# Weights laid out tile by tile, an earlier copy-out in the state update, and an opening on half of the tokens

## The edit

The host lays every large weight out so that each tile that one load brings is contiguous for each of the 128 partitions; a load then reads one run per partition. In the order of the state update, the step that copies the transposed output out of bank 4 ("epi4") stands ahead of the step that adds up the state and the output ("fin1"). The opening transposes four rows, runs the first group's blocks on the first 512 tokens, and transposes rows 4 to 7 between those matmuls. The first up load waits for row 1 where it waited for row 5, the second gate load for row 6 where it waited for row 7.

```diff
+FGROUPS = [(0, 2)] + [(3 * g - 1, 3) for g in range(1, 14)] + [(41, 2)]
+DROWS = [(0, 11), (11, 11), (22, 11), (33, 10)]
+COLS = lambda n: [(0, 16, c * 512, 512) for c in range(n)]
+WTILES = {"w_in": COLS(12) + [(0, 16, 6144, 16)], "w_out": COLS(4), "w_mq": COLS(1), "w_mkv": COLS(2), "w_mo": [(0, 4, 0, 2048)]}
+for _n in ("ffn1_wg", "ffn1_wu", "ffn2_wg", "ffn2_wu"):
+    WTILES[_n] = [(0, 16, f * 128, k * 128) for f, k in FGROUPS]
+for _n in ("ffn1_wd", "ffn2_wd"):
+    WTILES[_n] = [(f, k, db * 512, 512) for db in range(4) for f, k in DROWS]
+WSIZE = {n: sum(k * c for _, k, _, c in v) for n, v in WTILES.items()}
+def lay_tiles(a, tiles):
+    out = []
+    for r, k, c, nc in tiles:
+        out.append(a[r * 128:(r + k) * 128, c:c + nc].reshape(k, 128, nc).transpose(1, 0, 2).reshape(128, k * nc))
+    return np.concatenate(out, axis=1)
...
-    def pool_w(self, e, key, b, n, src, ncols, after):
+    def pool_w(self, e, key, b, src, after):
 
         e.wait_all(after)
-        t = self.wview(b, n, ncols, src.shape[0] // 128)
-        e.dma_start(out=t, in_=src.rearrange("(c p) f -> p c f", p=128)).then_inc(*self.sig("ld_w%d" % b).mark(*key))
+        e.dma_start(out=self.Wa[:, b * 2048:b * 2048 + src.shape[1]], in_=src).then_inc(*self.sig("ld_w%d" % b).mark(*key))
+
+    def wtile(self, name, i, c0=0, c1=None):
+
+        sizes = [k * nc for _, k, _, nc in WTILES[name]]
+        nc = WTILES[name][i][3]
+        a = sum(sizes[:i])
+        return self.w[name][:, a + c0 * nc:a + (sizes[i] if c1 is None else c1 * nc)]
...
+        for tb in range(4):
+            self.act_sq0(e, tb)
             if tb:
-                self.act_rowT(e, ("A1", tb - 1), self.XT, (tb - 1) * 128, [], 2 * ((tb - 1) % 4))
+                self.act_rowT(e, ("A1", tb - 1), self.XT, (tb - 1) * 128, [], 2 * (tb - 1))
+        self.act_rowT(e, ("A1", 3), self.XT, 384, [], 6)
+        self.act_sq0(e, 4)
+        self.act_sq0(e, 5)
+        self.act_silu(e, 1, 0, 0, [self.V.at("pw2")])
+        self.act_rowT(e, ("A1", 4), self.XT, 512, [], 4)
+        self.act_sq0(e, 6)
+        self.act_silu(e, 1, 0, 1, [self.V.at("pw2")])
+        self.act_rowT(e, ("A1", 5), self.XT, 640, [], 6)
+        self.act_sq0(e, 7)
+        self.act_rowT(e, ("A1", 6), self.XT, 768, [], 4)
+        self.act_rowT(e, ("A1", 7), self.XT, 896, [], 6)
...
+    def act_sq0(self, e, tb):
+        e.wait_ge(*self.sig("ld_x%d" % tb).at(0))
+        if tb >= 4:
+            e.wait_ge(*self.V.at("xn", "A1", tb - 4))
+        e.activation(out=self.junk0, in_=self.xr[tb], func=AF.Square, scale=D ** -0.5, accum_out=self.ssh[tb % 4]
+                     ).then_inc(*self.A.mark("sqh", "A1", tb))
+        e.wait_ge(*self.A.at("sqh", "A1", tb))
+        self.act_rsqrt(e, self.rsh[tb % 4], self.ssh[tb % 4], 1.0, "rsh", "A1", tb)
+
     def dve_start(self, e):
...
+        for tb in range(4):
+            self.dve_xn0(e, tb)
             if tb:
-                self.dve_rowT(e, ("A1", tb - 1), self.XT, (tb - 1) * 128, [], 2 * ((tb - 1) % 4))
+                self.dve_rowT(e, ("A1", tb - 1), self.XT, (tb - 1) * 128, [], 2 * (tb - 1))
+        self.dve_rowT(e, ("A1", 3), self.XT, 384, [], 6)
+        self.dve_xn0(e, 4)
+        self.dve_xn0(e, 5)
         e.wait_ge(*self.P.at("pwT"))
         e.tensor_copy(out=self.pw2[:], in_=self.ps[7][:, 0:88]).then_inc(*self.V.mark("pw2"))
+        self.dve_ht(e, 1, 0, 0, [])
+        self.dve_rowT(e, ("A1", 4), self.XT, 512, [], 4)
+        self.dve_xn0(e, 6)
+        self.dve_ht(e, 1, 0, 1, [])
+        self.dve_rowT(e, ("A1", 5), self.XT, 640, [], 6)
+        self.dve_xn0(e, 7)
+        self.dve_rowT(e, ("A1", 6), self.XT, 768, [], 4)
+        self.dve_rowT(e, ("A1", 7), self.XT, 896, [], 6)
...
+    def order(self, n, h, i):
+
+        if (n, h) == (1, 0) and i < 4:
+            return i % 2, i // 2
+        return i // 2, i % 2
+
+    def pe_open(self, e):
+        rows = {(0, "up"): (), (1, "gate"): (4,), (1, "up"): (5, 6, 7)}
+        for i in range(4):
+            fc, t2 = self.order(1, 0, i)
+            for b, pb, name, wk in ((0, 0, "gate", "g"), (3, 2, "up", "u")):
+                W = self.wview(b, 3, 256, 16)
+                e.wait_ge(*self.w_at(b, wk, 1, 0, 0))
+                e.wait_all(self.bank[pb + i % 2])
+                for kc in range(16):
+                    self.xt_wait(e, "A1", kc, range(4 * t2, 4 * t2 + 4))
+                    ins = e.matmul(self.ps[pb + i % 2], W[:, kc, fc * 128:(fc + 1) * 128], self.XT[:, kc, t2 * 512:(t2 + 1) * 512],
+                                   kc == 0, kc == 15)
+                ins.then_inc(*self.P.mark(name, 1, 0, fc, t2))
+                if (i, name) == (0, "up"):
+                    self.pe_pwT(e)
+                for tb in rows.get((i, name), ()):
+                    self.pe_rowT(e, ("A1", tb), self.xn0[tb % 2], 4 + 2 * (tb % 2))
+            self.bank[i % 2] = [self.A.at("silu", 1, 0, fc, t2)]
+            self.bank[2 + i % 2] = [self.V.at("ht", 1, 0, fc, t2)]
 
...
             yield "yield", 0
+            if g == 1 and c > 0:
+                yield "epi4", c - 1
             if g % 2:
                 yield "fin1", (c, g // 2)
-            if g == 1 and c > 0:
-                yield "epi4", c - 1
...
-        self.pool_ffn(e, 1, 0, 0, [[[], x(5)], [x(7), x(7)]])
+        self.pool_ffn(e, 1, 0, 0, [[[], x(1)], [x(6), x(7)]])
```

More of the change, by code:

```diff
@@ L199, in __init__ @@
         self.selc = ext("selc", [16, NSEL])
-        self.w = {n: ext(n, WSHAPES[n]) for n in WNAMES}
+        self.w = {n: ext(n, [128, WSIZE[n]] if n in WTILES else WSHAPES[n]) for n in WNAMES}
         self.out = nc.dram_tensor("out", [S, D], F32, kind="ExternalOutput").ap()
@@ L262, in alloc @@
         self.xr = [self.big(11264 + 4096 * i, 2048, F32) for i in range(8)]
-        self.xn0 = [self.xn, self.big(0, 2048, BF16)]
-        self.junk0 = self.big(2048, 2048, BF16)
+        self.xn0 = [self.xn, self.big(4096, 2048, BF16)]
+        self.junk0 = self.big(6144, 2048, BF16)
         self.lay_inproj()
@@ L358, in act_start @@
                         ).then_inc(*self.sig("ld_bc").mark(i))
[L359 to L367, removed]
-            if tb:
-                self.act_rowT(e, ("A1", tb - 1), self.XT, (tb - 1) * 128, [], 2 * ((tb - 1) % 4))
+        for tb in range(4):
+            self.act_sq0(e, tb)
+            if tb:
+                self.act_rowT(e, ("A1", tb - 1), self.XT, (tb - 1) * 128, [], 2 * (tb - 1))
[10 more added lines that the diff above has]
+        self.act_rowT(e, ("A1", 7), self.XT, 896, [], 6)
         e.wait_ge(*self.sig("ld_bc").at(2))
@@ L373, in act_start @@
         e.mul(out=self.bc16[:, 16:32], in_=self.bc16[:, 16:32], mul=-1.0).then_inc(*self.A.mark("aneg"))
-    def dve_start(self, e):
[L376 to L384, removed]
+    def act_sq0(self, e, tb):
[6 more added lines that the diff above has]
+        self.act_rsqrt(e, self.rsh[tb % 4], self.ssh[tb % 4], 1.0, "rsh", "A1", tb)
@@ L385, in dve_start, with dve_xn0 @@
+    def dve_xn0(self, e, tb):
+        e.wait_ge(*self.A.at("rsh", "A1", tb))
+        if tb == 0:
+            e.wait_ge(*self.sig("ld_wp0").at(0))
+        if tb >= 2:
+            e.wait_ge(*self.P.at("xT", "A1", tb - 2, 1))
+        e.stt(out=self.xn0[tb % 2], in0=self.xr[tb], scalar=self.rsh[tb % 4], in1=self.wpr, op0=ALU.mult, op1=ALU.mult
+              ).then_inc(*self.V.mark("xn", "A1", tb))
+    def dve_start(self, e):
+        for tb in range(4):
+            self.dve_xn0(e, tb)
             if tb:
-                self.dve_rowT(e, ("A1", tb - 1), self.XT, (tb - 1) * 128, [], 2 * ((tb - 1) % 4))
+                self.dve_rowT(e, ("A1", tb - 1), self.XT, (tb - 1) * 128, [], 2 * (tb - 1))
+        self.dve_rowT(e, ("A1", 3), self.XT, 384, [], 6)
+        self.dve_xn0(e, 4)
+        self.dve_xn0(e, 5)
@@ L392, in pe_start, with pe_pwT @@
         e.wait_ge(*self.sig("ld_cb").at(0))
-        for tb in range(8):
-            self.pe_rowT(e, ("A1", tb), self.xn0[tb % 2], 2 * (tb % 4))
+        for tb in range(4):
+            self.pe_rowT(e, ("A1", tb), self.xn0[tb % 2], 2 * tb)
+    def pe_pwT(self, e):
         e.wait_ge(*self.sig("ld_cf").at(0))
@@ L655, in pool_gu @@
     def pool_gu(self, e, n, h, base, g, fc0, nf, before):
-        wg, wu = self.w["ffn%d_wg" % n], self.w["ffn%d_wu" % n]
+        wg, wu = self.wtile("ffn%d_wg" % n, g), self.wtile("ffn%d_wu" % n, g)
         b = (base + 6 * g) % 12
-        cs = slice(fc0 * 128, (fc0 + nf) * 128)
         gone = LASTFC[g - 2]
-        self.pool_w(e, ("g", n, h, g), b, 3, wg[:, cs], nf * 128, before[0] if g < 2 else [self.P.at("gate", n, h, gone, 1)])
-        self.pool_w(e, ("u", n, h, g), b + 3, 3, wu[:, cs], nf * 128, before[1] if g < 2 else [self.P.at("up", n, h, gone, 1)])
+        self.pool_w(e, ("g", n, h, g), b, wg, before[0] if g < 2 else [self.P.at("gate", n, h, gone, 1)])
+        self.pool_w(e, ("u", n, h, g), b + 3, wu, before[1] if g < 2 else [self.P.at("up", n, h, gone, 1)])
```

(62 more changed lines are left out.)

## The program it belongs to

```python
S = D_MODEL = 2048; D_FF = 5504      # 43 blocks of 128
h = h + 0.5 * rms_norm(swiglu(rms_norm(h, pre1), wg1, wu1, wd1), post1)
q, k, v, z, xbc, dt = split(rms_norm(h, mix_pre) @ w_in)       # w_in: 2048 x 6160
sb = stick_breaking(q, k, v)                                   # 8 heads of 128
y  = ssd(silu(conv(xbc)), dt) + d_skip * x                     # 16 heads of 64, state 128
y  = rms_norm(y * silu(z))
h = h + rms_norm(concat(rms_norm(sb), y) @ w_out, mix_post)
h = h + rms_norm(softmax(q_m k_mem^T) v_mem @ w_mo, mem_post)
h = h + 0.5 * rms_norm(swiglu(rms_norm(h, pre2), wg2, wu2, wd2), post2)
# swiglu(x, wg, wu, wd) = (silu(x @ wg) * (x @ wu)) @ wd
```

## The kernel as it stood

| what | value |
|---|---|
| time, three runs | 5448.33, 5585.98, 6116.82 us |
| profiled execution, its own time | 5475.22 us |
| span of the profiled core (slowest of 8) | 5473.7 us |
| spans of all cores | 5427.1 to 5473.7 us |
| TensorE matmul busy | 5146.9 us (94%) |
| VectorE, ScalarE, GpSimd busy | 1594.3, 1205.1, 673.7 us |
| queue of the weight loads | 403968 packets, 338.67 MB, 46.5% of 16 engines |
| packets under 2 KB, of all 568809 | 495056 |

### One profiled run, no edit

The page is one execution under the profiler, slowest core; times in us unless marked ns, Lnnn a source line. Parts: engine busy times, 40 slices in busy tenths (PEclk is TensorE's granted clock), DMA queues, the critical chain, the costliest instruction groups (busy, mean ns, idle before and its releaser), DMA issues.

```text
span 5473.7 us, 64393 instructions; the slowest of 8 cores (5427.1 to 5473.7 us)
## 1 busy us (share of the span) xinstructions
PE 5146.9 (94%) x25365; PEld 2377.2 (43%) x25365; DVE 1594.3 (29%) x2188; ACT 1205.1 (22%) x1941; POOL 673.7 (12%) x544
## 2 busy tenths in 40 slices
PE   7999999999999889989987798879999999999996
PEld 3444444444444434544433344434444444444442
DVE  2000121221012146435569863620001212210004
ACT  2000011000011123322269933720000110000000
POOL 0000000000000000036610033430000000000002
PEclk9999999999999998999999999989999999999998
DMA  9556586987477898676651155586656669866666
GB/s 170 73 70 84 77 148 119 158 147 125 63 120 137 142 195 178 107 143 133 133 110 47 24 162 187 179 192 80 82 70 87 126 115 151 159 112 83 116 103 165
DMA packets 568809, 666.66 MB, mean 122 GB/s; under 512 B 74744, under 2 KB 495056, under 8 KB 547648
## 3 DMA queue, kind: packets, MB, share of 16 engines
q0 software_dynamic: 403968, 338.67, 46.5%
q1 hardware_dynamic: 109936, 267.94, 15.6%
q10 hardware_dynamic: 54608, 55.92, 3.3%
HBM read 861.93 MB, written 138.94 MB: 183 GB/s over the span
## 4 chain that ended last, share of the span: by engine, by line
PE 82%; DMA 7%; DVE 4%; ACT 3%; issue 3%; POOL 1%; SPq 0%; DVEq 0%; ACTq 0%; POOLq 0%
PE ps L106 78%; PE ps L105 2%; ACT BIG L112 2%; DMA v_tok<-BIG 2%; DMA sz_tok<-BIG 1%; PE ps L109 1%; DVE R L124 1%; DMA xmB<-BIG 1%; ACT R L112 1%; DMA R<-yraw 1%; DVE BIG L139 1%; DVE R L139 1%; DMA BIG<-x 1%; DMA W<-ffn_wu 0%; POOL BIG L124 0%
## 5 line engine op out<-in xcount | busy, mean ns | idle before, releaser
L106 PE MATMUL ps<-XT,W 128*128 128x512 bf16 x12032 | 2647.0, 383 | 16.0 <-ACT BIG L115 9.0
L106 PEld LDWEIGHTS ps<-XT,W 128*128 128x128 bf16 x12032 | 1183.8, 99 | 1445.7 <-issue 99.2
L106 PE MATMUL ps<-W,BIG 128*128 128x512 bf16 (+1 forms) x7100 | 1533.9, 375 | 19.4 <-DVE BIG L139 10.9
L106 PEld LDWEIGHTS ps<-W,BIG 128*128 128x128 bf16 x7100 | 685.3, 99 | 836.9 <-issue 64.5
L124 DVE TENSOR_TENSOR BIG<-R,ps 128x512 bf16<-128x512 f32 x344 | 220.9, 683 | 2058.7 <-PE ps L106 2058.7
L112 ACT ACTIVATE R<-ps 128x512 f32<-128x512 f32 (+1 forms) x424 | 262.4, 661 | 2170.1 <-PE ps L106 2146.5
L151 POOL DMA_DIRECT2D W<-ffn_wg x60 | 68.6, 1144 | 1810.5 <-PE ps L106 1803.8
L112 ACT ACTIVATE BIG<-ps 128x512 f32<-128x512 f32 (+3 forms) x196 | 227.6, 1161 | 288.0 <-PE ps L106 192.6
L121 DVE COPY R<-ps 128x512 f32<-128x512 f32 (+2 forms) x139 | 104.2, 749 | 640.9 <-PE ps L106 595.1
L106 PE MATMUL ps<-BIG,W 128*128 128x512 bf16 x1024 | 241.7, 388 | 0.0
L106 PE MATMUL ps<-W,XT 128*128 128x512 bf16 x896 | 207.6, 385 | 24.6 <-ACT BIG L112 12.6
(11 more groups left out here) (113 smaller groups left out, 2646.8 us busy)
## 6 DMA issues: line engine op xcount, KB each, us to landing
W<-ffn_wg POOLq DMA_DIRECT2D x52, 1536.0 KB, 16.4
W<-ffn_wu POOLq DMA_DIRECT2D x52, 1536.0 KB, 19.1
W<-ffn_wd POOLq DMA_DIRECT2D x48, 1408.0 KB, 15.1
R<-h SPq DMA_DIRECT2D x56, 1024.0 KB, 6.0
h<-R SPq DMA_DIRECT2D x48, 1024.0 KB, 6.5
W<-w_in POOLq DMA_DIRECT2D x23, 2048.0 KB, 22.8
yraw<-R ACTq DMA_DIRECT2D x120, 256.0 KB, 6.1
R<-yraw SPq DMA_DIRECT2D x120, 256.0 KB, 8.0
```

The source lines that it names most:

```text
L106: return self.e.matmul(out, lhsT=lhsT, rhs=rhs, start=start, stop=stop)
```

## Measured

The edit cost 0.68% of the run time.

The changed kernel is slower by 0.7%: the ratio to the kernel before is 1.0068, with a 95% interval of 1.0045 to 1.0091. It took 5484.93 to 5490.18 us, against 5447.47 to 5453.7 us. Some executions of every kernel here are longer at a lower granted clock on the cores of one die or both, the profiled one of the changed kernel (5739.47 us) on cores 4 to 7, so the times compared in this document are of executions without this, and the changed kernel is read on cores 0 to 3, with spans of 5460.5 to 5476.8 us. The profiled execution of the kernel before took 5475.22 us.

The account below looks back on a forecast made before the run. TensorE was taken to bound the kernel, busy 5146.9 of 5473.7 us. From the fastest earlier time, 5448 us, gains of 8 us (opening) and 14 us (state update), 22 us together, gave 5426 us, range 5385 to 5485 us.

Parts of the forecast that it names:

- Outside the opening the weight loads were taken to change nothing: Feed-forward stretch, 200 to 700 us: TensorE never stops, DMA engines only 57% busy, so faster weight loads save nothing.
- The strongest way to the other side: Opening: second group's 6 MB weights wait behind rows; state update: delayed additions hold banks about 1 us, 32 places; 5475 us.
- The opening was to gain 8 us: Opening: gate loads keep nearer 272 GB/s, half-width matmuls start at about 42 us; estimated net gain 8 us.
- the later transposes as free: Opening: transposes of rows 4 to 7, about 7.5 us, are done between matmuls inside time idle or counted before.
- The earlier copy-out of the transposed output was to gain 14 us: State update: of TensorE's 23.8 us wait in 11 places, part moves to banks the additions free; 14 us gained.

## Review

### Why the prediction was wrong

The main cause of the slowdown is the length of the contiguous runs that the new weight layout makes. Each partition's share of a tile now comes in one run, 12 KB of it on the SBUF side for a gate tile, and small stores of activations take longer beside such runs. The layout alone made the kernel slower by 0.55% (0.35 to 0.74). With 64 bytes of padding after each row and everything else as in the changed kernel, the packets of the weight queue went back from 32000 to 403968 and the ratio fell from 1.0068 to 0.9982, some 47 us. The padding also takes GpSimd's time to issue a gate load back from 0.53 to 1.14 us, which no run separates from it; what the traces show to be slow with the long runs are the stores.

- **Outside the opening the weight loads were taken to change nothing, since TensorE never waits for them.** This is the step that failed. TensorE indeed never waits for weights in the feed-forward stages, but the loads share the DMA engines with stores that TensorE depends on through VectorE and ScalarE: the feed-forward output (yraw) is stored from three to five buffers, the projections' outputs (sz_tok, v_tok) from two, and a buffer can't be written again before its store has landed. Between 1690 and 1970 us the sz_tok and v_tok stores on the chain of waits took 5.54 to 12.23 us with the old layout; with the new one single stores of yraw, sz_tok and v_tok took 14.13 to 28.19 us. From 1650 to 1900 us VectorE waited 31.7 us for yraw stores, against 11.5 us before and 11.1 us with the padded rows. Of the yraw stores issued in that time 38 of 96 took over 14 us in the changed kernel, 69 of 192 with the layout alone, and none of 192 before or with padded rows. The time from the 7750th to the 11400th matmul, the end of the first feed-forward network and most of the projections, grew from 713.6 to 747.5 us. The strongest way to the other side was sought in the opening and the PSUM banks, and this one was not among them (its own sum, 1 us in 32 places on top of 5448 us, is 5480 and not 5475 us).
- **How a long run can do this.** In the packet records of core 1, a weight packet of 12288 bytes took 926 ns (median of 13440), and one of 768 bytes, before, 79 ns. A yraw store is 256 KB in 2048-byte rows, 8 for each of 16 engines; were each to stand behind one such weight packet, that is 8 x 0.93 = 7.4 us more, an estimate from these two rows. Before, the longest yraw store from 1650 to 1900 us took 9.5 us on that core, so this covers the 14.13 to 15.38 us on the chain and not the longest, 23.8 us. The Trainium skill (DMA: Bandwidth & Descriptors, Queues, rings and completion order) says that each engine takes turns between its queues by whole packets, each usually of several descriptors. The runs agree in their direction: the same bytes in nearly the same places but in short packets bring no loss, and with each tile in four runs (a packet of 2816 bytes took 229 ns) the longest yraw stores took 13.4 to 15.5 us. That the turns are taken so, and that one packet stands before each row, was not seen directly.
- **The opening was to gain 8 us, with matmuls from 42 us.** The sign was wrong. With long runs the gate weights do land earlier, at 26.7 us and not 53.4, and the dense matmuls start at 45.01 us, not 53.61, but at the expense of the token rows: the median landing of the eight row loads rose from 25.1 to 36.1 us, and the fourth row's transposes moved from 31.68 to 42.75 us. The time to the 400th matmul grew from 113.9 to 120.1 us. With the old layout the same new order made it 134.3 us, since the gate weights then land at 52.6 us whatever the order, TensorE idles 19.10 us before them, and the transposes of the last four rows leave that idle time and come between the matmuls. The granted clock fell as well: it was 0.66, a mix of the two levels of 2.4 and 1.2 GHz, from 60 to 80 us on core 1 of the changed kernel, where TensorE was busy for 12.21 of the 20 us amid the stalls, and 1.00 with the kernel before. The prediction counted the later transposes as free, and it took the load's earlier landing without the rows' later one: both used the same full engines.
- **The earlier copy-out of the transposed output was to gain 14 us of a 24 us wait.** The size came near, the way to it only in part. In the changed kernel the wait of 24.2 us for the copy is gone and 10.1 us of waits for VectorE's additions stand in its place, as forecast. But the copy-out alone left 19.1 us of such waits, and TensorE's idle time in the state update (from the 11400th to the 14750th matmul) did not fall: 120.4 us before, 122.2 us with it. The kernel was still faster by 0.38% (0.19 to 0.58), about 21 us, and the state update 16.4 us shorter, as its matmuls took 606.2 us and not 622.1, at a granted clock of 0.979 where it was 0.952. Why is not shown, so it is partly luck that the size came near. Nor is the gain a sum with the layout's. With the layout alone the wait for the copy is already 7.4 us instead of 24.2, and the state update 19.1 us shorter; adding the copy-out to that brought only 0.07%, within the intervals. GpSimd, which works in the state update, issues a load of w_in in 0.59 us instead of 1.20, which may be why; no run isolated that, and with four runs for each tile (0.80 us) the state update was as long as before.
- **The sum.** Forecast were 22 us of gain, 5426 us, with a range of 5385 to 5485 us. Three executions took 5484.93 to 5490.18 us. By the medians of the stretches: opening +6.2, feed-forward +2.2, its end and the projections +33.9, state update -15.7, the rest +2.9, in all +29.5 us; the timed ratio says +37 (0.0068 x 5450).

### What to carry to other kernels

A load that nobody waits for is still traffic: before its runs are made longer, look for small stores on the chain of waits that share its engines, and give them more buffers or keep the runs of the bulk loads short. Read the longest landings of such stores in the stretch where they are on the chain, not the median over the kernel, which stayed at 5.4 and 5.3 us for yraw while the kernel slowed, and keep stores and loads apart. In an opening that is full of DMA, starting with less data helps only if the last input of the first matmul lands earlier, and work that filled idle time must stay there.

### What the runs showed of the hardware

- The same bytes in a twelfth of the packets (32000 for 403968) lower the weight queue's share from 44.9% to 34.9% of the 16 engines (core 1, before and after), and the median landing of a w_in load from 20.7 to 15.9 us, yet the kernel is slower. A packet of 12288 bytes took 926 ns; the 16 packets of 768 bytes in its place took 79 ns each, 1264 ns in all.
- The landing of a 256 KB yraw store depends on the length of the weight packets beside it: the longest of each core from 1650 to 1900 us took 9.0 to 11.4 us beside weight packets of mostly 1024 bytes (padded rows), 13.4 to 15.5 us beside mostly 2560 to 4096 bytes (four runs for each tile), and 23.8 to 27.4 us beside mostly 10240 to 16384 bytes (the changed kernel).
- A gap of 64 bytes after 1 to 2 KB in HBM is enough to bring the packets of the weight queue back to the rows' size (403968 packets again).
- GpSimd's time to issue a load falls with the number of runs: 1.14 us for a gate tile in the old layout (2048 runs), 0.53 us in the new one (128 runs).
- Around the stalls of the new opening the granted clock was 0.66 in one stretch of 20 us (60 to 80 us, core 1), between full and half clock, with TensorE busy for 12.21 us of it, and 1.00 again in the next.
